# Own-query work at level 6, level-1 masks behind T, three modulation slabs out of the z stretch, and masks loaded in parts

## The diff under test

- The own-query products (`a_t` times the query gram, `q_d` times q) are made on VectorE behind level 6 and no longer between the second and third batch of the front. The query gram goes to another PSUM bank.
- GpSimd's level-1 mask of a batch waits for the first T of that batch (`t_made`) and no longer for A (`a_made`).
- The three slabs of `w_ada` behind the first two gate slots go to the conv stretch, and the slabs between gate slots are spread otherwise.
- The masks come in two loads, of the parts that are used: `keep` goes to its place at once, and `joins_raw` holds 2 units of 7 masks; before, all 5 units of 8 masks were loaded and copied.
- Two gate rows move from the front to a new point behind the second chunk state, weight halves are split one half later, and the norm sums of the next pair's q move from state 1 to state 2.

```diff
-ROWS_AT = (..., ("s0v", 2), ("s1r", 2), ("s2r", 2), ("ends", 2), ("oks", 2), ("own", 2))
-ROWS_FRONT = 8
+ROWS_AT = (..., ("s0v", 2), ("s1r", 2), ("nq", 2), ("s2r", 2), ("ends", 2), ("oks", 2), ("own", 2))
+ROWS_FRONT = 6
...
-HIGHS_AT = {"first": 6, "front": 6, **{f"lvl{lvl}": 6 + lvl for lvl in range(1, LEVELS)}, "s0v": 14, "s1r": 16, "s2r": 17, "ends": 18, "oks": 19, "own": 20}
-LOWS_AT = {"first": 4, "front": 5, **{f"lvl{lvl}": 5 + lvl for lvl in range(1, LEVELS)}, "s0v": 13, "s1r": 14, "s1v": 15, "s2r": 16, "s2v": 17, "ends": 18, "own": 19}
+HIGHS_AT = {"first": 5, "front": 5, **{f"lvl{lvl}": 5 + lvl for lvl in range(1, LEVELS)}, "s0v": 13, "s1r": 15, "s2r": 17, "ends": 18, "oks": 19, "own": 20}
+LOWS_AT = {"first": 3, "front": 4, **{f"lvl{lvl}": 4 + lvl for lvl in range(1, LEVELS)}, "s0v": 12, "s1r": 13, "s1v": 14, "s2r": 15, "s2v": 16, "ends": 17, "own": 19}
...
-ADA_AFTER = {... for n, many in ((2, 1), (3, 2), (4, 2))}
+ADA_AFTER = {... for n, many in ((1, 1), (2, 1), (3, 2), (4, 1))}
...
-        if w in (W_SWQ - 1, W_GATE + 1):
+        if w == W_SWQ - 1:
             many = 3
-        elif W_DN <= w < W_Z:
-            many = 2 if (w - W_DN) % 3 == 0 and W_DN < w < W_DN + 19 else 1
+        elif W_DN <= w < W_DN + 22:
+            many = 2 - (w - W_DN) % 2
...
-        pool.dma_start(dm_raw[:, :, :, :], unit_masks.rearrange("p (u m n) -> p u m n", m=M_KINDS, n=P)).then_inc(dm_in, 16)
+        masks = unit_masks.rearrange("p (u m n) -> p u m n", m=M_KINDS, n=P)
+        pool.dma_start(keep[:, :, :], masks[:, :, M_KEEP, :]).then_inc(dm_in, 16)
+        pool.dma_start(joins_raw[:, :, :, :], masks[:, 0:2, M_LVL:, :]).then_inc(dm_in, 16)
...
                     if lvl == 1:
-                        pool.wait_ge(a_made, 3 * p + b + 1)
+                        pool.wait_ge(t_made, 3 * p + b + 1)
...
             first_inverse(p, 1)
-
-            dve.wait_ge(decays, 4 * p + 2)
-            for j in range(2):
-                at = slice(2 * j, 2 * j + 2)
-                dve.tensor_tensor(a_t[:, at, :], a_t[:, at, :], part(bank[1], j).unsqueeze(1).to_broadcast([P, 2, P]), ALU.mult)
-                last = dve.tensor_tensor(q_d[:, at, :], q_d[:, at, :], qn[:, j, :].unsqueeze(1).to_broadcast([P, 2, P]), ALU.mult)
-            last.then_inc(own_made, 1)
             first_inverse(p, 2)
...                                            (behind the loop over the levels)
+            dve.wait_ge(decays, 4 * p + 2)
+            for j in range(2):
+                at = slice(2 * j, 2 * j + 2)
+                dve.tensor_tensor(a_t[:, at, :], a_t[:, at, :], part(bank[7], 2 + j).unsqueeze(1).to_broadcast([P, 2, P]), ALU.mult)
+                last = dve.tensor_tensor(q_d[:, at, :], q_d[:, at, :], qn[:, j, :].unsqueeze(1).to_broadcast([P, 2, P]), ALU.mult)
+            last.then_inc(own_made, 1)
...                                            (TensorE, level 1)
-                if lvl == 1:
-                    pe.wait_ge(own_made, p + 1)
...                                            (TensorE, ahead of the own outputs)
+            pe.wait_ge(own_made, p + 1)
...
-                    elif s == 1:
+                    elif s == 2:
                         norm_sums(p + 1, 2)
+                if s == 1:
+                    gate_rows(at_point["nq"])
```

More of the change, by code:

```diff
@@ L76 @@
 ROWS_FIRST = 4
-ROWS_AT = (*((f"lvl{lvl}", 2) for lvl in range(1, LEVELS)), ("s0v", 2), ("s1r", 2), ("s2r", 2), ("ends", 2), ("oks", 2), ("own", 2))
-ROWS_FRONT = 8
+ROWS_AT = (*((f"lvl{lvl}", 2) for lvl in range(1, LEVELS)), ("s0v", 2), ("s1r", 2), ("nq", 2), ("s2r", 2), ("ends", 2), ("oks", 2), ("own", 2))
+ROWS_FRONT = 6
 ROWS_PAIR = 2 * KT
 assert sum(n for _, n in ROWS_AT) + ROWS_FRONT == ROWS_PAIR
-HIGHS_AT = {"first": 6, "front": 6, **{f"lvl{lvl}": 6 + lvl for lvl in range(1, LEVELS)}, "s0v": 14, "s1r": 16, "s2r": 17, "ends": 18, "oks": 19, "own": 20}
-LOWS_AT = {"first": 4, "front": 5, **{f"lvl{lvl}": 5 + lvl for lvl in range(1, LEVELS)}, "s0v": 13, "s1r": 14, "s1v": 15, "s2r": 16, "s2v": 17, "ends": 18, "own": 19}
+HIGHS_AT = {"first": 5, "front": 5, **{f"lvl{lvl}": 5 + lvl for lvl in range(1, LEVELS)}, "s0v": 13, "s1r": 15, "s2r": 17, "ends": 18, "oks": 19, "own": 20}
+LOWS_AT = {"first": 3, "front": 4, **{f"lvl{lvl}": 4 + lvl for lvl in range(1, LEVELS)}, "s0v": 12, "s1r": 13, "s1v": 14, "s2r": 15, "s2v": 16, "ends": 17, "own": 19}
 ADA_PAIR = 5
 ADA_PAIRS = N_ADA - ADA_PAIR * HEADS // 2
-ADA_AFTER = {W_GATE + ROWS_PAIR // 4 * p + n: many for p in range(HEADS // 2) for n, many in ((2, 1), (3, 2), (4, 2))}
+ADA_AFTER = {W_GATE + ROWS_PAIR // 4 * p + n: many for p in range(HEADS // 2) for n, many in ((1, 1), (2, 1), (3, 2), (4, 1))}
 def stream_plan():
@@ L243, in hybrid_block_kernel @@
     nsq_q = nc.alloc_sbuf_tensor_at("nsq_q", [P, 2 * P], FP32, offset=ym_at + 2 * SEQ * 4)
-    dm_raw = nc.alloc_sbuf_tensor_at("dm_raw", [P, UNITS, M_KINDS, P], FP32, offset=phase)
-    dk_raw = nc.alloc_sbuf_tensor_at("dk_raw", [P, 2, P], FP32, offset=phase + size_of([P, UNITS * M_KINDS, P]))
+    joins_raw = nc.alloc_sbuf_tensor_at("joins_raw", [P, 2, LEVELS, P], FP32, offset=phase)
+    dk_raw = nc.alloc_sbuf_tensor_at("dk_raw", [P, 2, P], FP32, offset=phase + size_of([P, 2 * LEVELS, P]))
     r = region(phase + size_of([P, 2 * D]), after_act)
@@ L720, in _ @@
         exp_and_ln()
-        act.wait_ge(dm_cast, 3)
         for j in range(2):
@@ L726, in _ @@
         gates_to(0, HIGHS_AT["first"])
+        act.wait_ge(dm_cast, 2)
         for p in range(PAIRS):
@@ L762, in _ @@
                     copy_x(lvl, 1)
-                if lvl == 4:
+                if lvl == 5:
                     gate_values(2 * p)
@@ L930, in stream_to @@
                 cursor[0] += 1
[L932 to L936, removed]
         def ada_finish(section):
@@ L1105, in _ @@
         stream_to(W_GATE + 1)
-        dve.wait_ge(dm_in, 32)
-        dve.tensor_copy(keep[:, :, :], dm_raw[:, :, M_KEEP, :]).then_inc(dm_cast, 1)
-        dve.tensor_tensor(joins[:, :, :], dm_raw[:, 0, M_LVL:, :], dm_raw[:, 1, M_LVL:, :], ALU.add).then_inc(dm_cast, 1)
+        dve.wait_ge(dm_in, 48)
+        dve.tensor_tensor(joins[:, :, :], joins_raw[:, 0, :, :], joins_raw[:, 1, :, :], ALU.add).then_inc(dm_cast, 1)
         dve.tensor_copy(dk[:, :, :], dk_raw[:, :, :]).then_inc(dm_cast, 1)
@@ L1113, in _ @@
         dve.tensor_tensor(zv, zv, par[:, ONW:ONW + P].unsqueeze(1).to_broadcast([P, HEADS, P]), ALU.mult).then_inc(onwz, 1)
-        stream_to_ada(ADA_PAIRS)
         def update_t(p, lvl, b):
@@ L1164, in first_inverse @@
             dve.tensor_tensor(Tm[b][:, :, :], ident[:, :].unsqueeze(1).to_broadcast([P, batch_n[b], P]), Tm[b][:, :, :], ALU.subtract).then_inc(t_made, 1)
-        dve.wait_ge(dm_cast, 3)
+        dve.wait_ge(dm_cast, 2)
         dve.wait_ge(le_in, 32)
@@ L1216, in _ @@
                     lows_to(p, f"s{s}r")
-                lows_to(p, f"s{s}v")
+                if s < 2:
+                    lows_to(p, f"s{s}v")
             for j in range(2):
@@ L1225, in _ @@
                 dve.scalar_tensor_tensor(out=end[:, :, :], in0=s_3[:, :, :], scalar=par[:, c3:c3 + 1], in1=end[:, :, :], op0=ALU.mult, op1=ALU.add).then_inc(ends_made, 1)
+            lows_to(p, "s2v")
             lows_to(p, "ends")
@@ L1246, in _ @@
             dve.tensor_tensor(y_lo[:, 2 * p:2 * p + 2, :], bank[5][:, 0:2 * P].rearrange("p (c n) -> p c n", n=P), y_hi[:, 2 * p:2 * p + 2, :].bitcast(FP32), ALU.subtract).then_inc(o_lo, 1)
-        lows_to(PAIRS, "first")
+        lows_to(PAIRS, "front")
         cursor[0] = POS_W[W_MERGE + 1] + 1
@@ L1562, in query_gram @@
             pe.wait_ge(ktok_done, 2 * p + 2)
+            if p:
+                pe.wait_ge(own_made, p)
             for j in range(2):
-                last = pe.matmul(part(bank[1], j), kn[:, j, 0:P], qn[:, j, :], start=True, stop=True)
+                last = pe.matmul(part(bank[7], 2 + j), kn[:, j, 0:P], qn[:, j, :], start=True, stop=True)
             last.then_inc(grams, 1)
@@ L1593, in _ @@
             decay_sums(0, b)
-        gate_rows(ROWS_FRONT - ROWS_FIRST - ROWS_FRONT // 4)
         at_point = dict(ROWS_AT)
@@ L1610, in _ @@
             turn_t(0, 0)
-            gate_rows(ROWS_FRONT // 4)
+            gate_rows(2)
             pe.wait_ge(exponents, 4 * p + 4)
@@ L1732, in _ @@
                 decay_sums(p + 1, 1)
-                gate_rows(ROWS_FRONT // 2)
+                gate_rows(ROWS_FRONT - 2)
                 pe.wait_ge(o_lo, p + 1)
                 decay_sums(p + 1, 2)
-                gate_rows(ROWS_FRONT // 4)
         gate_rows(2 * D // 512 * KT - rows[0])
```

## What the kernel has to compute

```python
mod = silu(c) @ w_ada + b_ada            # shift1, scale1, gate1, shift2, scale2, gate2
h = rms_norm(x, norm1_w) * (1 + scale1) + shift1
proj = h @ w_in                          # deltanet q/k/v | z | beta | decay | attention q | k/v | gates
qkv = silu(depthwise_conv5(proj_qkv));  q, k = l2_normalize(q), l2_normalize(k)
# gated delta rule, per head and direction, in chunks:
#   A = strict_lower(beta * (k k^T) * decay);  T = (I + A)^-1
#   u = T (beta v);  w = T (beta k exp(g))
#   v_new = u - w S;  o = (q exp(g)) S + ((q k^T) * decay) v_new;  S = S exp(g_last) + k_dec^T v_new
y_dn = rms_norm(o_fwd + o_bwd) * silu(z)
y_sw = windowed_attention(q_sw, k_sw, v_sw)      # window 128, a sink per head
x = x + gate1 * ((sigmoid(gA) * (y_dn @ W_A) + sigmoid(gB) * (y_sw @ W_B)) @ w_out)
h = rms_norm(x, norm2_w) * (1 + scale2) + shift2
x = x + gate2 * (relu(h @ w_mlp_in) ** 2 @ w_mlp_out)
```

## The kernel as it stood

| what | value |
|---|---|
| time, median of 3 (lowest to highest) | 1303.75 us (1302.24 to 1304.69) |
| time of the profiled execution | 1308.08 us |
| its span on the slowest core; of all cores | 1306.3 us; 1279.4 to 1306.3 us |
| busy: TensorE, VectorE, ScalarE, GpSimd | 86%, 75%, 54%, 13% |
| chain that ended last: TensorE, VectorE, DMA, ScalarE, issue | 62%, 17%, 11%, 7%, 4% |
| bytes by DMA | 326.80 MB, mean 250 GB/s |

### Profiler output for the unedited kernel

How to read it: one execution, slowest core, us unless ns; L and a number is a source line. 1 busy time by engine, 2 the same in 40 slices (tenths; PEclk the granted TensorE clock), 3 DMA queues, 4 the chain that set the end, 5 groups by cost and what they waited for, 6 DMA issues and landing times.

```text
span 1306.3 us, 16429 instructions; the slowest of 8 cores (1279.4 to 1306.3 us)
## 1 busy us (share of the span) xinstructions
PE 1120.6 (86%) x6486; PEld 973.8 (75%) x6486; DVE 984.0 (75%) x1152; ACT 711.7 (54%) x1035; POOL 176.2 (13%) x190
## 2 busy tenths in 40 slices
PE   0521999999999996898898898899998899999998
PEld 0321779999999985787787786777876677777776
DVE  3579567897788667765776757775977888889887
ACT  0300846554344457355455445456756677777775
POOL 0000000232111111520431520520000000000000
PEclk9955899999799987787799989997999899999999
DMA  9999495787678779354255253266999699999995
GB/s 289 334 323 337 141 322 168 244 291 262 211 235 269 258 228 315 119 193 166 97 187 172 97 194 129 100 255 206 336 346 366 222 338 348 331 347 346 329 348 208
DMA packets 48220, 326.80 MB, mean 250 GB/s; under 512 B 5632, under 2 KB 6656, under 8 KB 10640
## 3 DMA queue, kind: packets, MB, share of 16 engines
q1 hardware_dynamic: 43248, 307.11, 68.5%
q0 software_dynamic: 4896, 18.65, 4.6%
HBM read 320.50 MB, written 5.24 MB: 249 GB/s over the span
## 4 chain that ended last, share of the span: by engine, by line
PE 62%; DVE 17%; DMA 11%; ACT 7%; issue 4%; SPq 0%; DVEq 0%; ACTq 0%; POOLq 0%
PE bank L1346 16%; PE bank L1348 15%; PE bank L1347 15%; DMA raw<-in_adastream_dram 6%; DVE w_lo L919 6%; DMA raw<-in_wstream_dram 4%; ACT w_hi L511 4%; PE bank L1627 3%; PE bank L1621 3%; DVE ada_acc L897 3%; PE bank L1377 2%; PE bank L1605 1%; ACT scaled L538 1%; DVE amat L1159 1%; ACT act_hi L540 1%
## 5 line engine op out<-in xcount | busy, mean ns | idle before, releaser
L919 DVE TENSOR_TENSOR w_lo<-raw,w_hi 128x1024 fp32r<-128x1024 f32 x284 | 343.9, 1245 | 88.0 <-ACT w_hi L511 85.0
L511 ACT ACTIVATE w_hi<-raw 128x1024 fp32r<-128x1024 f32 x284 | 290.9, 1056 | 144.6 <-DMA raw<-in_wstream_dram 92.0
L1346 PE MATMUL bank<-w_hi,h_hi 128*128 128x512 f32 x416 | 184.0, 442 | 21.4 <-DVE w_lo L919 17.6
L1346 PE MATMUL bank<-act_hi,w_hi 128*128 128x264 f32 (+1 forms) x640 | 186.5, 291 | 0.0
L1348 PE MATMUL bank<-act_lo,w_hi 128*128 128x264 f32 (+1 forms) x640 | 183.2, 286 | 0.0
L1347 PE MATMUL bank<-act_hi,w_lo 128*128 128x264 f32 (+1 forms) x640 | 182.9, 286 | 0.0
L897 DVE SCALAR_TENSOR_TENSOR ada_acc<-raw,csilu,ada_acc 128x2048 f32<-128x2048 f32 x63 | 148.0, 2349 | 31.5 <-DMA raw<-in_adastream_dram 30.4
L1347 PE MATMUL bank<-w_hi,h_lo 128*128 128x512 f32 x416 | 171.6, 413 | 0.0
L1348 PE MATMUL bank<-w_lo,h_hi 128*128 128x512 f32 x416 | 171.5, 412 | 0.0
L491 POOL TENSOR_TENSOR a_lvl<-amat,joins 128x384 f32<-128x384 f32 (+1 forms) x72 | 106.3, 1491 | 168.2 <-DVE amat L1159 94.2
L1347 PEld LDWEIGHTS bank<-act_hi,w_lo 128*128 128x128 f32 x640 | 124.1, 194 | 0.9
(11 more groups left out here) (296 smaller groups left out, 2067.7 us busy)
## 6 DMA issues: line engine op xcount, KB each, us to landing
raw<-in_wstream_dram SPq DMA_DIRECT2D x128, 1024.0 KB, 9.3
raw<-in_adastream_dram SPq DMA_DIRECT2D x80, 1024.0 KB, 9.0
raw_acc<-in_wstream_dram SPq DMA_DIRECT2D x22, 1024.0 KB, 15.0
raw_late<-in_wstream_dram SPq DMA_DIRECT2D x22, 1024.0 KB, 16.2
raw<-in_mostream_dram SPq DMA_DIRECT2D x14, 1024.0 KB, 12.6
raw_acc<-in_mostream_dram SPq DMA_DIRECT2D x10, 1024.0 KB, 13.8
raw<-in_adalast_dram SPq DMA_DIRECT2D x8, 1024.0 KB, 5.4
raw_late<-in_mostream_dram SPq DMA_DIRECT2D x8, 1024.0 KB, 12.1
```

The lines of the kernel that those rows point to most:

```text
L511: act.activation(w_hi[q % 4][:, :], raw[buffer(pos)][:, half * PIECE:(half + 1) * PIECE], ACT.Copy).then_inc(hi_done, 1)
L919: dve.tensor_tensor(w_lo[q % 4][:, :], raw[buffer(POS_W[w])][:, half * PIECE:(half + 1) * PIECE], w_hi[q % 4][:, :].bitcast(FP32), ALU.sub ...
L1346: pe.matmul(out, a_hi, b_hi, start=first, stop=False)
```

## Forecast, written ahead of the run

Weight loads at busy DMA were taken to bound the z stretch and first front, VectorE each front. 10 - 3 + 15 - 6 = 16 us, and some more for the clock, gave 1286 us, range 1272 to 1298.

## Measured

Change in run time: -2.7%.

The changed kernel takes 1267.75 us in the median (1265.46 to 1271.96), beside 1303.51 us for the kernel before; the ratio is 0.9729 with a 95% interval of 0.9702 to 0.9757. In some executions one or both dies run at a lower granted clock than usual, whatever the kernel, and such executions are left out of all ratios here.

The account below looks back on a forecast made before the run.

Parts of the forecast that it names:

- Bytes out of the z stretch: z stretch and first front: smaller masks save 4.3 us, two fewer slabs before the third gate slot 6.5; about 10 counted.
- 3 us for three more slabs in the conv stretch: Conv stretch: the three slabs moved there should mostly hide beside the busy TensorE; 3 us charged as loss.
- A share of 0.70 of the DMA and 19.74 of 25 us of VectorE: Conv stretch: these profile figures were given as grounds that three more slabs mostly hide there.
- The front: Each pair's front, where VectorE is the chain: 3.7 us saved a pair, 15 us for four.
- 2.3 us from the subtractions that GpSimd held up: Each front: with the mask behind T, the three subtractions save about 0.9 + 0.7 + 0.7 us.
- 1.4 us from the own-query work: Each front: four own-query operations of 0.41 us, starting 0.33 us apart, leave it, saving 1.4 us.
- What comes back behind level 6: Behind level 6 and between states: own-query work and two gate rows, half hidden by waits, cost 1.5 us a pair, 6 us.
- The clock: In the fronts: TensorE, idle less, keeps its clock higher, for "some more" beyond the 16 us sum.

## Afterwards

### Why the prediction was too small

**Where the 36 us come from.** The main cause is that the four head pairs take 324 us in place of 357 (from the first exponential to the first sigmoid, median of the cores). The prediction had 9 us there, 15 gained in the fronts less 6 charged behind them, and something under 2 us more for the clock. Everything that the change does in the pairs, with three slabs of modulation and the whole masks left in the z stretch, measures 0.9732 of the kernel before; the whole change measures 0.9729. It takes two halves of about the same size: own-query work and mask alone make the pairs 16.2 us shorter, re-laid rows, splits, norm sums and slab order alone 14.2 us, both 33.5 us. The whole kernel's median core gains 25 us: 33 in the pairs and 6.6 in the z stretch, less 11 up to the end of the conv stretch and 4 behind the pairs, where the cause was not looked for. The slowest core gains 11 us more than the median one (see below).

**Bytes out of the z stretch: right there, nothing in the sum.** This step failed by its charge. The prediction counted 10 us for fewer mask bytes and two fewer slabs ahead of the third gate slot, and charged 3 us for three more slabs in the conv stretch. The part from the last convolution to the first exponential became 6.6 us shorter (47.7 to 41.1 us). The new order of slabs puts a slab of the first pair there too: with it and the three slabs and the whole masks left, the part takes 50.5 us, so taking them out is worth 9.4 us, close to the 10. The first wait for weights shrank from 16.13 to 14.61 us, the second, 10.72 us, went away, and ScalarE's copies of v became the limit. But the conv stretch cost 7 us and not 3. VectorE runs two tiles ahead, so it works on three slabs of this stretch ahead of the first tile's convolution where it worked on two, and on five ahead of the second's where it worked on three; each takes 2.35 us. From the last scaled activation to the first tile's SiLU is 75.3 us in place of 70.0; with the slabs left where they were it is 70.5. From the first tile to the last is 246.5 us, before 244.7. TensorE's waits from 140 to 240 us on the changed kernel's slowest core (total, times, longest) show the stall:

```profile
PE bank L1342 <- DVE w_lo L921: 3.2, 4, 1.3
PE bank L1342 <- DVE act_lo L962: 2.8, 1, 2.8
```

On the slowest core of the kernel before, the same view has 1.2 us in three waits for `w_lo`. The single wait for `act_lo` is on five of the eight cores, where the part up to the first SiLU takes 75 to 77 us, and not on the other three, where it takes 73 to 74; no core of the kernel before has it, and its cause was not looked for. A share of 0.70 of the DMA and 19.74 of 25 us of VectorE was read as room from one window, 425 to 450 us, at the end of the stretch; 5.3 of the 7 us are lost ahead of the first tile. Another 4 us of the changed kernel's profiled execution are lost before the first activation, where the two kernels do the same; in the other kernels with the slabs left alone that point lies at 133.9 to 134.6 us, before at 133.2, changed at 137.2. The cause of that wasn't found.

**The front: mechanism right, size too small.** The prediction's 15 us for four fronts took 2.3 us from the subtractions that GpSimd held up and 1.4 us from the own-query work. Both came as said (1.64, 1.25 and 1.24 us became 0.69, 0.56 and 0.56). It missed the split of a weight half behind the third batch, 2.28 to 1.22 us by the same mechanism: it too reads two operands from SBUF beside GpSimd's mask. From the exponential to the end of that split it is 11.8 us for 16.4 (third pair, core 4), 4.6 us in place of 3.7. Over the four pairs the first copy of level 2 comes about 18.6 us sooner behind the exponentials. The Trainium skill, "SBUF — State Buffer", section "Who interferes with whom", says that a VectorE instruction with two SBUF inputs contends with a GpSimd instruction that reads SBUF, that the shared ports are an exclusive lock, and that the order of issue decides who is blocked. The trace of before agrees. GpSimd's mask ran from 692.23 to 694.00 us, and the subtraction issued at 692.91 ended at 694.55, 0.55 us behind it, about as if it had begun only then (it takes 0.69 us alone). The mask itself, issued 0.05 us behind a VectorE product of two SBUF operands that ran to 692.87, took 1.77 us where it takes 1.29 in the changed kernel.

```profile
692.23 1.77 POOL L491 TENSOR_TENSOR a_lvl<-amat,joins 128x512 f32<-128x512 f32 x1 [9.25 <-DVE amat L1159]
```

**What comes back behind level 6: wrong sign, the main step that failed.** The prediction charged 1.5 us a pair, 6 us, for own-query work and two gate rows that come back behind level 6 and between the states. With own-query work and mask alone that is what happens between the states: the first to the third state of the second pair take 14.9 us for 13.5. But the re-laying of the rows and what goes with it is the cure, not a second charge. In the kernel before, TensorE's norm sum of the next pair's q stood in the second state and waited there for ScalarE, which first had two splits to do and a logarithm (L684), since that logarithm frees the bank that the sum is written to (chain of waits on core 4, before):

```profile
664.52 0.36 ACT vdec L771
664.88 1.89 ACT w_hi L511 x2
666.77 0.59 ACT nsq L684
667.36 0.14 issue
667.50 0.67 PE bank L1527 x2
```

With the norm sum one state later and two gate rows before it, TensorE has work for that time. The same place after, same core:

```profile
652.11 0.38 ACT vdec L773
652.48 0.04 issue
652.53 0.75 PE bank L1678 x4
653.27 0.23 PE bank L1342
```

First to third state take 12.1 us, also with the own-query work behind level 6. Norm sum and rows were not moved one without the other, so how the gain divides between them is not shown. A weight half that VectorE split ahead of the ends of the states is now split behind them, and the part from the third state to the next exponential takes 17.0 us for 18.6. From the first state to the next exponential that is 3.9 us gained in the first pair, 3.0 in the second and in the third and 1.6 in the last, 11.5 us, where 6 were charged: at over 17 us the largest error of the sum. The prediction read the two rows as work put onto the path, and didn't look at what TensorE waited for at the place where they go.

**The clock: named, and priced at under 2 us.** In the pairs TensorE's granted clock was at half (1.2 GHz) for 37.5 us before and for 11.9 us after, median of the cores; the rest of the time it was at full (2.4 GHz) on most cores. Before, on the eight cores together, it fell 29 times near the end of a pair (66 to 84 us behind its exponential), 18 times within a front (5 to 9 us) and 12 times in level 1 (14 to 18 us); after, it never fell at the first or the last of these places, and seven times within a front. Two windows on core 7 of before, the first ahead of the third pair's front and the second over it, where TensorE waits for VectorE several times:

```profile
687.00:697.00 10.00, 10.00 (x77) 9.42 (x77) 3.95 (x12) 9.07 (x27) 3.12 (x6) 1.00 0.49 162
697.00:710.00 13.00, 9.11 (x45) 6.84 (x43) 12.79 (x29) 4.41 (x8) 4.89 (x4) 0.87 0.23 81
```

In the last three pairs of the kernel before, the first copy of level 2 on ScalarE starts 23.0 or 23.1 us behind the pair's exponential in 15 of 24 cases and 24.6 us or more in nine (25.5 in two, on the cores at 0.81). The nine are just those in which the clock fell 16 to 18 us behind the exponential. In the changed kernel it starts at 18.4 or 18.5 us in all 24. So a fall in level 1 goes with 1.6 us on the same work. That the clock is the cause is read from the traces; no run held the waits and changed only the clock. It is no large part: the fronts' 18.6 us and the 11.5 us behind the levels leave about 3 of the 33 us of the pairs, for the clock and for single steps of the levels together.

**The slowest core.** The median of the cores fell by 25 us (1287.1 to 1262.1), the slowest by 36 (1306.3 to 1270.2). In the profile of before, cores 2 and 3 stand at a granted clock of 0.81 for 130 us of the pairs, which took them 368.3 and 375.2 us where the median took 357.0. Their mean over the span is 0.921 and 0.915; no core in the four executions of the changed kernel has a mean below 0.938. Against executions of the kernel before on another chip (1296.84 to 1313.27 us) the kernel with the pairs' part alone still measures 0.973. Executions of the kernel before in which no core's mean is below 0.93 took 1295.46 to 1304.86 us on the chips of the experiments. One execution of the kernel with the pairs' part alone, of 1277.55 us, has a core at 0.921, so the change does not rule such spells out. Whether it makes them rarer, or by how much they add to its gain, stays open.

### What to carry to other kernels

When splits or other releases of a buffer move by one step, move the loads that go into that buffer with them: here all that was done in the pairs but the order of the slabs was worth 0.3%, and with it 2.7%. Before charging work that is put onto another place, look at what the engine waits for there; two gate rows between states cost nothing here, together with a norm sum moved away, since TensorE was waiting for ScalarE. A transfer moved from a stretch that is short of bandwidth into one that has some left can still cost time through the engine that works on it, here VectorE ahead of the first tiles.

### What the runs showed of the hardware

The granted clock has a third level here beside half and full. In a window of the kernel before on core 3, the last three columns are clock, DMA share and GB/s:

```profile
550.00:575.00 25.00, 24.45 (x166) 23.26 (x166) 18.49 (x19) 12.70 (x22) 12.81 (x9) 0.81 0.40 132
```

It lasts 103 to 135 us in five profiled executions and takes two neighbouring cores (2 and 3 here; 4 and 5, 6 and 7, or 0 and 1 in other runs), while the other two cores of the same die stay at full. The Trainium skill, "TensorE: Matmul & The Clock Gate", section "Seeing it yourself", names a peak-current limiter with this level, 13/16, and says that it takes the whole die. These traces agree with the level and not with its reach: it takes a pair of cores.
